# An expert loop whose gate and up product is split into three fp32r matmuls

### Which function is being tuned?

```python
for e in range(N_EXPERTS):
    he = jax.nn.silu(t @ w_gate[e]) * (t @ w_up[e])      # (1024 x 1024) @ (1024 x 256), twice
    out = out + gates[:, e:e + 1] * (he @ w_down[e])
...
return _layer_norm(DN_ALPHA * x + (1.0 + g2) * y, ln_g[i, 1], ln_b[i, 1])
```

### What does the change do?

The rows and the weights are each split into a rounded part (fp32r, by ACT) and a rest (the number less its rounded part, by DVE). The rests of the weights are written over the weights; the rounded weights go to a region that is free in this stage. hidden becomes three fp32r matmuls per step: rounded by rounded, rounded by rest, rest by rounded. The transposed rows, which ACT and DVE copied one half each before, are rounded by ACT and their rests formed by DVE, both halves each.

```diff
+        xgT_hi = [parts_at(f"xgT_hi{i}", "reg_work", (2 + i) * D, [P, KD, P]) for i in range(2)]
+        xgT_lo = [parts_at(f"xgT_lo{i}", "reg_klo", i * D, [P, KD, P]) for i in range(2)]
+        wgu_hi = [parts_at(f"wgu_hi{i}", "reg_x", i * KD * 2 * FF, [P, KD, 2 * FF]) for i in range(2)]
+        wgu_lo = [parts_at(f"wgu_lo{i}", r, 0, [P, KD, 2 * FF]) for i, r in enumerate(("reg_mod", "reg_up"))]
...
             def hidden(i, b):
-                pe.wait_ge(ld_gu[b], i * 32 + 32)
-                pe.wait_ge(xgT_outA, i * 2 + (b + 1))
                 pe.wait_ge(xgT_outV, i * 2 + (b + 1))
                 for k in range(KD):
-                    ins = mm(PS[:, 2 + b, :], xgT[b][:, k, :], wgu[b][:, k, :], k == 0, k == KD - 1)
+                    if k % 4 == 0:
+                        pe.wait_ge(gu_lo, i * 4 + (2 * b + k // 4 + 1))
+                    ins = mm_parts(PS[:, 2 + b, :], xgT_hi[b][:, k, :], xgT_lo[b][:, k, :],
+                                   wgu_hi[b][:, k, :], wgu_lo[b][:, k, :], k == 0, k == KD - 1)
                 ins.then_inc(hid_done, 1)
...
# ACT
             def rows_out(i, b):
                 act.wait_ge(xgT_done, i * 2 + (b + 1))
-                nc.scalar.activation(xgT[b][:, 0:4, :], PS[:, 0, :].rearrange("p (k q) -> p k q", k=4), ACT.Copy).then_inc(xgT_outA, 1)
+                for half in range(2):
+                    nc.scalar.activation(xgT_hi[b][:, half * 4:half * 4 + 4, :],
+                                         PS[:, half, :].rearrange("p (k q) -> p k q", k=4), ACT.Copy).then_inc(xgT_outA, 1)
+
+            def round_gu(i, b):
+
+                act.wait_ge(ld_gu[b], i * 32 + 32)
+                if not isinstance(i, int):
+                    act.wait_ge(hid_done, i * 2 + (b - 1))
+                for half in range(2):
+                    ks = slice(half * 4, half * 4 + 4)
+                    nc.scalar.activation(wgu_hi[b][:, ks, :], wgu[b][:, ks, :], ACT.Copy).then_inc(gu_hi, 1)
...
+            act.wait_ge(w_acc, 1)
+            round_gu(0, 0)
             rows_out(0, 0)
+            round_gu(0, 1)
             silu(0, 0)
             rows_out(0, 1)
             with act.Fori(0, rounds) as i:
                 for b in range(2):
+                    round_gu(i + 1, b)
                     silu(i + b, 1 - b)
                     rows_out(i + 1, b)
...
# DVE
             def rows_out(i, b):
-                dve.wait_ge(xgT_done, i * 2 + (b + 1))
-                dve_.tensor_copy(xgT[b][:, 4:8, :], PS[:, 1, :].rearrange("p (k q) -> p k q", k=4)).then_inc(xgT_outV, 1)
+                for half in range(2):
+                    ks = slice(half * 4, half * 4 + 4)
+                    dve.wait_ge(xgT_outA, i * 4 + (2 * b + half + 1))
+                    ins = dve_.tensor_tensor(xgT_lo[b][:, ks, :], PS[:, half, :].rearrange("p (k q) -> p k q", k=4),
+                                             xgT_hi[b][:, ks, :].bitcast(F32), ALU.subtract)
+                ins.then_inc(xgT_outV, 1)
+
+            def rest_gu(i, b):
+
+                for half in range(2):
+                    ks = slice(half * 4, half * 4 + 4)
+                    dve.wait_ge(gu_hi, i * 4 + (2 * b + half + 1))
+                    dve_.tensor_tensor(wgu_lo[b][:, ks, :], wgu[b][:, ks, :], wgu_hi[b][:, ks, :].bitcast(F32),
+                                       ALU.subtract).then_inc(gu_lo, 1)
...
+            rest_gu(0, 0)
             rows_out(0, 0)
+            rest_gu(0, 1)
             gated(0, 0)
             rows_out(0, 1)
             with dve.Fori(0, rounds) as i:
                 for b in range(2):
                     hidden_out(i, b)
+                    rest_gu(i + 1, b)
                     gated(i + b, 1 - b)
                     rows_out(i + 1, b)
                     result_out(i, b)
```

More of the change, by code:

```diff
@@ L352, in build_trunk @@
         ld_dn = [sem(f"ld_dn{i}") for i in range(2)]
+        gu_hi = sem("gu_hi")
+        gu_lo = sem("gu_lo")
         idx_set = sem("idx_set")
@@ L804, in turn_rows @@
                 if not (isinstance(i, int) and i == 0 and b == 0):
-                    pe.wait_ge(xgT_outA, i * 2 + b)
                     pe.wait_ge(xgT_outV, i * 2 + b)
```

### What does the profiler show before the change?

How to read it: one execution, slowest core, us unless ns; L and a number is a source line. 1 busy time by engine, 2 the same in 40 slices (tenths; PEclk the granted TensorE clock), 3 DMA queues, 4 the chain that set the end, 5 groups by cost and what they waited for, 6 DMA issues and landing times.

```text
span 1227.6 us, 17502 instructions
## 1 busy us (share of the span) xinstructions
PE 1131.0 (92%) x5806; PEld 813.1 (66%) x5806; DVE 607.3 (49%) x1190; ACT 292.8 (24%) x653; POOL 237.5 (19%) x270
## 2 busy tenths in 40 slices
PE   0999799999999999999999958999999999999962
PEld 0656699999999999997888846454455454545421
DVE  7296456666666565566477772222222222222238
ACT  0432533334333333334221110000000000000102
POOL 1000211111111111114233321112212211211227
PEclk9999899999999999999999965999999999999997
DMA  9977100000000000001112106888988999998755
GB/s 344 333 285 271 48 8 8 6 6 7 6 6 6 13 6 6 6 0 34 36 69 70 69 35 229 282 305 295 324 305 309 325 318 320 343 320 305 279 223 203
DMA packets 128273, 195.27 MB, mean 159 GB/s; under 512 B 33778, under 2 KB 107506, under 8 KB 120306
## 3 DMA queue, kind: packets, MB, share of 16 engines
q1 hardware_dynamic: 117588, 178.08, 42.3%
q0 software_dynamic: 10656, 16.80, 3.8%
HBM read 189.60 MB, written 27.26 MB: 177 GB/s over the span
## 4 chain that ended last, share of the span: by engine, by line
PE 88%; DVE 8%; DMA 2%; issue 1%; ACT 1%; POOLq 0%; DVEq 0%; SPq 0%; POOL 0%; ACTq 0%
PE banks L518 76%; PE banks L647 5%; PE banks L810 3%; DVE reg_mod L1064 2%; PE banks L616 1%; PE banks L825 1%; PE banks L749 1%; PE banks L675 1%; PE banks L528 1%; DMA reg_mod<-in_b_mod_dram 1%; DVE reg_x L1425 0%; DVE reg_up L1420 0%; DVE bn L1421 0%; PE banks L560 0%; DVE bn L1422 0%
## 5 line engine op out<-in xcount | busy, mean ns | idle before, releaser
L518 PE MATMUL banks<-reg_mod,reg_work 128*128 128x512 f32 x432 | 193.6, 598 | 0.9 <-DVE reg_work L1376 0.9
L518 PE MATMUL banks<-reg_up,reg_work 128*128 128x512 f32 x432 | 191.5, 593 | 1.9 <-DVE reg_work L1384 1.6
L518 PE MATMUL banks<-reg_work 128*128 128x64 f32 x1152 | 145.0, 271 | 1.5 <-DVE reg_h L1162 1.4
L518 PEld LDWEIGHTS banks<-reg_work 128*128 128x128 f32 x1152 | 139.0, 192 | 4.4 <-DVE reg_work L1139 1.5
L518 PEld LDWEIGHTS banks<-reg_mod,reg_work 128*128 128x128 f32 x432 | 80.3, 192 | 89.2 <-issue 89.2
L518 PEld LDWEIGHTS banks<-reg_up,reg_work 128*128 128x128 f32 x432 | 79.4, 191 | 88.3 <-issue 86.1
L928 ACT ACTIVATE reg_work<-banks,neg_max 128x128 f32<-128x128 f32 (+7 forms) x128 | 94.9, 742 | 179.0 <-DVE neg_max L1129 170.4
L1139 DVE COPY reg_work<-banks 128x512 f32<-128x512 f32 (+1 forms) x192 | 100.0, 547 | 52.6 <-PE banks L647 52.5
L1380 DVE TENSOR_TENSOR reg_work<-banks,reg_work 128x256 f32<-128x256 f32 x36 | 15.3, 425 | 214.3 <-ACT reg_work L1015 214.3
L1129 DVE TENSOR_REDUCE neg_max<-banks 128x1 f32<-128x128 f32 (+7 forms) x128 | 96.9, 757 | 35.6 <-PE banks L518 33.2
L1015 ACT ACTIVATE reg_work<-banks 128x256 f32<-128x256 f32 x36 | 13.8, 384 | 353.4 <-PE banks L518 353.4
(11 more groups left out here) (258 smaller groups left out, 1692.6 us busy)
## 6 DMA issues: line engine op xcount, KB each, us to landing
reg_mod<-in_w_gate_dram SPq DMA_DIRECT2D x18, 1024.0 KB, 5.9
reg_mod<-in_w_up_dram SPq DMA_DIRECT2D x18, 1024.0 KB, 8.2
reg_mod<-in_w_down_dram SPq DMA_DIRECT2D x18, 1024.0 KB, 7.0
reg_up<-in_w_gate_dram SPq DMA_DIRECT2D x18, 1024.0 KB, 5.8
reg_up<-in_w_up_dram SPq DMA_DIRECT2D x18, 1024.0 KB, 8.1
reg_up<-in_w_down_dram SPq DMA_DIRECT2D x18, 1024.0 KB, 7.1
reg_up<-in_w_mod_dram SPq DMA_DIRECT2D x16, 1024.0 KB, 5.8
reg_x<-in_x_dram SPq DMA_DIRECT2D x2, 2048.0 KB, 14.3
```

Source lines behind the costliest of these rows:

```text
L518: return nc.tensor.matmul(o, a, b, start=start, stop=stop, skip_group_check=True)
```

### What were the times without the change?

| | before |
|---|---|
| time, median of 3 (us) | 1230.78 (1230.17 to 1232.31) |
| span of the profiled execution (us) | 1227.6 |
| TensorE busy | 1131.0 us, 92% |
| DVE busy | 607.3 us, 49% |
| ACT busy | 292.8 us, 24% |
| GpSimd busy | 237.5 us, 19% |
| in 900 to 950 us: TensorE, DVE, ACT busy (us of 50) | 50.00, 12.05, 4.91 |
| in 900 to 950 us: granted clock, DMA share, GB/s | 1.00, 0.89, 308 |

### What did the forecast say?

Bound: load, rounding, rests, gating, rows' rests, product and hops, 8.9 + 1.9 + 4.6 + 0.4 + 1.35 + 5.7 + 0.4 = 23.25 us per two tiles. Adding 7 us over 35 tiles and 2 us at the start gave 1240, lowered to 1238 us (1220 to 1256).

### Did it help?

Slower: a run takes 3.4% more time than it did.

The changed kernel takes 1272.19 us (median; 1269.71 to 1277.57) against 1230.99 us: a ratio of 1.0338 with a 95% interval of 1.0315 to 1.0362, so it is slower by 41 us. The span of the profiled execution is 1269.8 us against 1227.6 us.

What follows compares the result with a forecast made beforehand.

Steps and rivals of the forecast that it cites:

- one closed ring over two tiles: Expert loop, one buffer from load to product end: 23.25 us for two tiles, 11.62 us each, 0.2 us more than before.
- TensorE's gain: Expert loop: gate and up product falls from 7.03 to 5.7 us, TensorE alone about 10.05 us per tile instead of 11.42.
- The steps of ACT and DVE: Between weight load and product: ACT rounds the first half in about 1.9 us, DVE forms both halves' rests in about 4.6 us.
- the load term of the ring: Expert loop, product end to up weights landed: up load issued 0.8 us after, landing 8.1 us later, 8.9 us in all.
- the strongest case for a faster kernel: Expert loop: DVE's later-stored results let loads land 1.5 us sooner; tile 10.9 us, kernel about 1213 us; chance of faster 0.22.
- A second term: TensorE in the expert loop: idles over 1 us per tile, product still put at 5.7 us, with no allowance for the clock.
- A third term, the start of the loop: Before the first product: ACT and DVE add work behind the index table, about 2 us more.

### Why was the prediction wrong, and where it was right?

**The main cause of the slower time was foreseen in kind, not in size.** In the changed kernel DVE writes the rests of the weights over the weights, so a buffer can be loaded again only when the product is done. Load, rounding, rests, gating, rows' rests and product then follow one another in one closed ring over two tiles. With the rests in other memory and the load no longer waiting for the product, the kernel took 1213.3 us; with the rests in that same other memory and the load still waiting for the product, 1269.2 us. The wait of the load for the product, with what is strung up between them, is worth 56 us, more than the whole slowdown of 41 us. Without it the split would have been faster than the kernel before (1230.7 us in the same runs).

**TensorE's gain was sized rightly and was not what counted.** The prediction put the product at 5.7 us and TensorE's own work at 10.05 us per tile; the trace shows 5.74 us at the full clock and, in tiles that TensorE sets, 10.03 us. The time it gave back was lost to waiting for the ring.

**The steps of ACT and DVE were sized rightly.** Rounding of a half: 1.9 us predicted, 1.91 us measured. Rests of both halves: 4.6 us predicted, 2 x 2.29 us measured.

**The step that failed was the load term of the ring, put at 8.9 us from the end of the product to the landing of the next weights.** It was read from the kernel before and taken over unchanged. In the changed kernel the up weights landed 9.1 and 8.3 us after issue in the median instead of 8.1 us, and 10.17 us in one ring of the trace, where 10.98 us passed from the end of the product to the landing (967.96 to 978.94). With gathers and scatters cut to 16 of 128 rows the landing was 8.1 and 8.2 us and the kernel fell by about 1% (ratio to the kernel before 1.0244 instead of 1.0338). Cutting the down weights to an eighth changed nothing (1274.9 us).

Late landings go with a gather that is issued shortly before the load. In the kernel before, the gather came 2.8 us ahead of the gate load (945.30 and 948.10 us) and the landing was 8.1 us. In the changed kernel ten up loads whose gather was over 3 us ahead of the gate load landed in 7.9 to 8.3 us, and 21 whose gather was only 1.4 to 2.0 us ahead landed in 8.2 to 10.5 us, 9.5 us in the median. The gather comes closer in two ways. Behind a short tile DVE isn't late, but the product in between is shorter: from the issue of the down load to that of the gate load it took 5.7 us (962.39 to 968.12) instead of 7.1 us (941.00 to 948.10), while the gather followed the down load by 4.3 us in both kernels. In other tiles DVE forms the result behind the rests, and GpSimd stores and gathers later: the down load was issued at 898.25 us, the gather at 904.56 us, the gate load at 906.38 us, and the up weights took 10.25 us. The run with cut rows shows that gathers and scatters have their part in the delay. That their moment decides is argued, as no run moved the gather alone. The prediction had looked the other way: as the strongest case for a faster kernel it named that later storing would bring the loads in sooner.

**A second term was missing: the clock.** The prediction noted that TensorE would idle over 1 us per tile but kept 5.7 us for the product. After 2.8 us with 0.5 us of work the granted clock was 0.50 for 3.2 us, and the product took 7.1 us; in other pairs of tiles it took up to 8.6 us. The Trainium skill says in "TensorE: Matmul & The Clock Gate", Part 1, that the throttled state is the default and activity releases it; the trace agrees, with the clock at 0.50 just after the pause and at 0.99 once the product had run for a while.

**The two hide each other.** Transposes that nobody uses in TensorE's pauses kept the clock at 1.00 and gained only about 6 us alone (1266.4 us), since the loads then landed 9.5 us after issue. Cut rows alone gained about 12 us of the 1272 (ratio 1.0338 to 1.0244). Both together brought the ratio to 1.0095 and two tiles to 22.9 us, against 24.7 us in the changed kernel and 23.25 us in the prediction. The trace of the changed kernel suggests how: in the pair of tiles from 958 to 993 us the ring of the even buffer had the late load and a product at the full clock (10.98 and 5.74 us), that of the odd buffer a load that landed in 8.2 us and the slow product of 7.1 us. Both rings take over 24 us, and taking away one loss leaves the other ring. Predicted had been 1238 us, a ratio of 1.0057. So the two causes together are some 30 us (0.0243 of 1230 us) of the 34 us by which the forecast was short.

**A third term, the start of the loop, was too small.** The prediction added about 2 us ahead of the first product. The first product did end 2.2 us later, but the third began 7.4 us later than in the kernel before (788.43 against 781.02 us), and 7.3 us later (788.28 us) in the run with cut rows and filler. In the kernel before, the first two tiles took only 20.3 us (gate loads of the even buffer at 767.95 and 788.22 us), less than a ring; the prediction compared the ring with full tiles only. This accounts for about 5 us. It is also why that run ended at 1240.3 us although its ring of 22.9 us was shorter than the predicted one: that it came so close to the forecast is in part luck, a ring put too long and a start put too short.

### What carries over to other kernels?

When a change shortens the product but puts steps between load and use, add up the ring from the freeing of a buffer to its next freeing, and ask which of its steps still needs the buffer: overwriting the loaded data with a derived form keeps the whole ring closed, while a place of its own for the derived form lets the next load start many microseconds sooner. A ring that comes out within 2% of the time before is no tie, if its terms were read from a kernel without pauses. Here the pauses cost clock and the shorter product moved a gather close to a load, and both made the ring longer. Neither loss showed its size until both were taken away together.

### What did the runs show of the hardware that had not been expected?

Two cuts of the same size had different effects. Loading an eighth of the down weights took away 0.9 MB per tile (HBM reads fell from 189.60 to 158.41 MB over the execution) and didn't make the kernel faster. Gathering and scattering an eighth of the rows also took away 0.9 MB per tile and took about 1% off the time. The pages of the changed kernel and of the one with cut rows:

```profile
HBM read 189.60 MB, written 27.26 MB: 171 GB/s over the span
```

```profile
HBM read 173.09 MB, written 10.75 MB: 146 GB/s over the span
```

So it was not the number of bytes that made the gate and up weights land late.

DVE's subtractions of 2.29 us also hold up GpSimd. Its timeline in the kernel after, a copy of 128 indices that otherwise takes 0.18 us and the issue of a gather that otherwise takes 1.03 us:

```profile
1027.72 2.27 POOL L1570 COPY dst_now<-dst_u 128x1 uint32 x1
1030.84 2.23 POOL L1561 DMA_INDIRECT reg_work<-h_rows,idx_now  x1 [0.85 <-POOL dst_now L1570]
```

DVE was subtracting from 1027.65 to 1032.15 us. The Trainium skill says in "SBUF — State Buffer", under "SBUF: two separate sides", that a DVE operation with two inputs in SBUF and a GpSimd operation that reads SBUF exclude each other on a shared pair of ports; these rows agree, as the copy of 2.27 us ends with the first of the two subtractions (at about 1029.9 us). The issue of the gather ended only at 1033.07 us, past the start of the next gate load's issue at 1032.86 us. What this delay costs by itself was not measured.
